# A hybrid streaming layer: the 28 projection tiles of a core's own frames move from the projection into the delta rule's slots

## The diff under test

`project` keeps the 21 whole tiles alone, in the order kr/gates, two ckv, k, v, two ckv. The 28 own tiles form groups of up to three that share one PSUM bank (`fill_ps`, taken from the delta rule's eight, whose phases now rotate through seven single banks instead of four pairs). `FILL_STEPS` says how many of their 448 products TensorE does at which place of which slot: 192 in slots -2 and -1 (cq and q), the others in slots 0 to 5 (z_g and z_m). Their weights stay in the projection's ring of three tiles: three tiles are loaded in the projection, the others by SyncE in the slots, in order with its other transfers. The results are no longer stored to DRAM: ScalarE copies cq, z_g and z_m into place, VectorE convolves q out of PSUM. Each own frame is scaled once, on the input side (`hn_own`). The up-weights and ckv are loaded in slot 6, into the room of the ring. GpSimd's masks and decay products stand where they stood; only its wait for cq is another.

```diff
 def tile_order():
-    whole = [("bakr", 0)] + [("ckv", j) for j in range(C_TILES)] + [("k", j) for j in range(HEADS)] + [("v", j) for j in range(HEADS)]
-    own = [("cq", j) for j in range(C_TILES)] + [("q", j) for j in range(HEADS)] + [("zg", j) for j in range(HEADS)] + [("zm", j) for j in range(HEADS)]
...
+    ckv = [("ckv", j) for j in range(C_TILES)]
+    return [("bakr", 0)] + ckv[:FRONT - 1] + [("k", j) for j in range(HEADS)] + [("v", j) for j in range(HEADS)] + ckv[FRONT - 1:]
+GROUPS = [("cq", 0, 3), ("cq", 3, 1)] + [(name, j, min(3, HEADS - j)) for name in ("q", "zg", "zm") for j in range(0, HEADS, 3)]
...
             def load_w(t, u):
                 before = t - RAW // 2
-                if before in nth_whole:
-                    DVE.wait(sp, order(nth_whole[before], 2 * u + 1), "lo")
-                else:
-                    PE.wait(sp, before, "p0")
+                if before >= 0:
+                    DVE.wait(sp, order(before, 2 * u + 1), "lo")
...
+                if t == FRONT:
+                    ACTS.wait(dve, KT - 1, "own")
+                    DVE.done(dve.tensor_tensor(hn_own[:], hn_own[:], rstd_b[:, None, T - OWN_Q:].to_broadcast([P, KT, OWN_Q]), ALU.mult), 0, "own")
...
+BANKS = 7
+FILL_STEPS = {(-2, "start"): 48, (-2, "y"): 16, (-2, "sum"): 48, (-1, "X"): 48, (-1, "P6"): 32}
+MOVED_AT = [(-2, "start"), (-2, "middle"), (-2, "middle"), (-1, "middle"), (-1, "end")]
+for n_slot, (_, _, n_tiles) in enumerate(GROUPS[len(MOVED_AT):]):
+    FILL_STEPS |= {(n_slot, "y"): 2 * n_tiles, (n_slot, "X"): 7 * n_tiles, (n_slot, "Y4"): 7 * n_tiles}
+    MOVED_AT.append((n_slot, "middle"))
...
             def slot(c, live):                       # SyncE
                 if live(c + 3) and c + 3 >= 2:
                     load(c + 3, "k", "v")
+                fill_weights(c, True)
                 if live(c + 2):
                     bounce(c + 2)
                 if c == -2:
                     load_rest()
+                fill_weights(c, False)
...
+            def fill(c, hook):                       # TensorE
+                for _ in range(FILL_STEPS.get((c, hook), 0)):
+                    n, k = divmod(steps[0], KT)
+                    steps[0] += 1
...
+                    if k == 0 and n == first and g:
+                        group_moved(pe, g - 1)
+                    if k % HK == 0:
+                        weights_loaded(pe, early, t, k // HK)
+                    last = pe.matmul(group_bank(g)[:, n - first], early.w_raw[:, raw(t, k // HK), k % HK], early.hn_own[:, k, OWN_Q - w:],
+                                     start=(k == 0), stop=(k == KT - 1))
...
+                fill(c, "start")
                 if now:
                     for g in G2:
                         heads("kS", c, keys(c), S, g, [(DVE, c - 1, f"S{g}")])
...
+                fill(c, "y")
                 if now:
                     for g in G2:
                         heads("y", c, Yc, R[:, c % 2], g, [(DVE, c, f"Y5_{g}"), (ACTS, c, "Y6"), (DVE, c, f"R{g}")])
...
+                fill(c, "sum")
                 if c == -2:
                     query_sum()
                 for name, at_slot in QUERY_SLOT.items():
                     if name in pairs and at_slot == c:
                         query_pair(pairs.index(name))
+                fill(c, "X")
                 if mid:
                     act(m, "Yx")
                     for g in G2:
                         turn("X", m, Ym, g)
                     pool(m, "C4")
                     for g in G2:
                         heads("P4_", m, C4, Ym, g)
+                    fill(c, "Y4")
...
+                    fill(c, "P6")
                     dve(m, "Y5_1")
                     corner("P6", m, Lm[:, :, 0:64], Ym[:, :, 64:])
```

More of the change, by code:

```diff
@@ new lines, with __init__ @@
+FILL = [(name, first + i) for name, first, count in GROUPS for i in range(count)]
+GROUP_END = [sum(count for _, _, count in GROUPS[:g + 1]) for g in range(len(GROUPS))]
+OWN_Q = OWN + PRE
+RAW, HK = 6, KT // 2
+FIRST_COLUMN = {"q": 0, "k": HEADS * P, "v": 2 * HEADS * P, "zg": Z_G0, "cq": CQ0, "ckv": CKV0, "zm": Z_M0}
+class Early:
+    def __init__(self, space):
+        self.hn_own = space.sb_right("hn_own", [P, KT, OWN_Q])
+        self.w_raw = space.sb_right("w_raw", [P, RAW, HK, P])
+        self.w_in = [space.sem(f"w_in{u}") for u in range(RAW)]
@@ L148, in project, with raw, weights_loaded, load_weights @@
+def raw(t, u):
+    return (2 * t + u) % RAW
+def weights_loaded(eng, early, t, u):
+    eng.wait_ge(early.w_in[raw(t, u)], 16 * ((2 * t + u) // RAW + 1))
+def load_weights(eng, early, a, t, u, n=P):
+    src = a["w_bakr"] if t == 0 else a["w_tiles"][t - 1]
+    eng.dma_start(early.w_raw[:, raw(t, u), :, 0:n], src[:, HK * u:HK * u + HK]).then_inc(early.w_in[raw(t, u)], 16)
+def project(nc, a, d, par, ident, out, stored, mix, early, g_all, g_hi, g_lo, beta, eg, egl, edl, eg_in, egl_in):
     tiles = ORDER
-    whole = [t for t, (kind, _) in enumerate(tiles) if kind in WHOLE_KINDS]
@@ L150, in project @@
-    nth_whole = {t: f for f, t in enumerate(whole)}
-    conv = [t for t, (kind, _) in enumerate(tiles) if kind in "qkv"]
+    N = len(tiles)
+    conv = [t for t, (kind, _) in enumerate(tiles) if kind in "kv"]
     nth_conv = {t: n for n, t in enumerate(conv)}
[L153 to L157, removed]
+    SPLIT, XS, QUARTERS = 4, 3, 4
@@ L160, in project @@
     W = TOKEN_TILES * HEADS
-    OWN_Q = OWN + PRE
     with ExitStack() as ctx:
@@ L209, in project @@
         size = lambda t: BAKR if t == 0 else P
[L210 to L220, removed]
         def order(f, q):
             return FRONT * q + f if f < FRONT else QUARTERS * f + q
-        SPLITS = {order(f, q): (f, q) for f in range(len(whole)) for q in range(QUARTERS)}
+        SPLITS = {order(f, q): (f, q) for f in range(N) for q in range(QUARTERS)}
         def split_used(eng, n):
@@ L324, in high @@
             def high(f, q):
-                t, n, i = whole[f], size(whole[f]), order(f, q)
-                loaded(act, t, q // 2)
+                n, i = size(f), order(f, q)
+                weights_loaded(act, early, f, q // 2)
                 split_used(act, i - SPLIT)
-                ACTS.done(act.copy(w_hi[:, i % SPLIT, :, 0:n], raw_quarter(t, q)[:, :, 0:n]), i, "hi")
+                ACTS.done(act.copy(w_hi[:, i % SPLIT, :, 0:n], raw_quarter(f, q)[:, :, 0:n]), i, "hi")
             act.wait_ge(par_in, 16)
@@ L453, in _ @@
             for t in range(N):
-                f = nth_whole.get(t)
-                if f is not None and FRONT - 1 <= f and f + 1 < len(whole):
+                if FRONT - 1 <= t and t + 1 < N:
                     for q in range(QUARTERS):
[L457 to L462, removed]
-                    DVE.done(dve.memset(pre[:, u, 0:PRE], 0.0), sum(1 for x in conv if x < t and x in nth_whole), "zero")
-                    own(sum(1 for x in conv if x < t and x in nth_whole), "zero")
+                        low(t + 1, q)
                 move(t)
-                if t == whole[4]:
+                if t == FRONT:
+                    ACTS.wait(dve, KT - 1, "own")
+                    DVE.done(dve.tensor_tensor(hn_own[:], hn_own[:], rstd_b[:, None, T - OWN_Q:].to_broadcast([P, KT, OWN_Q]), ALU.mult), 0, "own")
+                if t == FRONT + 2:
                     ACTS.wait(dve, 0, "beta")
@@ L519, in _ @@
             for t in range(FRONT, N):
-                f = nth_whole.get(t)
-                if t < FRONT + ASIDE:
-                    DVE.wait(pe, 0, f"var{t - FRONT}")
-                else:
-                    DVE.wait(pe, acc_before(t), "e0")
-                if f is not None:
-                    if acc_before(t) in nth_whole:
-                        DVE.wait(pe, nth_whole[acc_before(t)], "e1")
-                    for k in range(KT):
-                        if k % QK == 0:
-                            DVE.wait(pe, order(f, k // QK), "lo")
-                        for c in range(2):
-                            terms(t, f, c, k)
-                else:
-                    n = frames(t)
-                    ACTS.wait(pe, KT - 1, "own")
-                    for k in range(KT):
-                        if k % HK == 0:
-                            loaded(pe, t, k // HK)
-                        last = pe.matmul(acc_of(t)[:, 0:n], w_raw[:, raw(t, k // HK), k % HK], hn_own[:, k, OWN_Q - n:], start=(k == 0), stop=(k == KT - 1))
-                    PE.done(last, t, "p0")
-                if t == whole[3]:
+                for c in range(2):
+                    if t == FRONT:
+                        DVE.wait(pe, 0, f"var{c}")
+                    else:
+                        DVE.wait(pe, acc_before(t), f"e{c}")
+                for k in range(KT):
+                    if k % QK == 0:
+                        DVE.wait(pe, order(t, k // QK), "lo")
+                    for c in range(2):
+                        terms(t, c, k)
+                if t == FRONT + 1:
                     pe.wait_ge(bakr_back, 16)
```

(77 more changed lines are left out.)

318 lines of the change are left out of this document (164 added, 154 removed).

## What the kernel has to compute

```python
h = rmsnorm(x, ln_in_w) @ w_in
qkv, z_g, b_g, a_g, cq, ckv, kr, z_m = split(h)
q, k, v = split(silu(causal_conv4(qkv, conv_buf)))
o_g, new_ssm = gated_delta_rule(l2norm(q), l2norm(k), v, g(a_g), sigmoid(b_g), ssm0)   # 8 heads, 128 x 128 state
o_g = rmsnorm(o_g, gdn_norm_w) * silu(z_g)
c_kv = rmsnorm(ckv, kv_norm_w)                                                         # 512 latents
o_m = latent_attention(rmsnorm(cq) @ w_q_up, c_kv, rope(kr)) * silu(z_m)               # block-causal, 8 heads
y = rmsnorm(x + concat(o_g, o_m) @ w_out)
```

## The kernel as it stood

| what | us |
|---|---|
| time, median of 3 runs | 1163.3 |
| the profiled execution: span of its slowest core (the profile has no other time of it) | 1163.4 |
| spans of the 8 cores | 1144.0 to 1163.4 |
| TensorE busy in all | 1037.9 (89%) |
| TensorE busy between 150 and 540 us | 390.0 |
| own tiles in the projection: idle of TensorE while one waited for its weights | 3.0 |
| first instruction of the delta rule | 599.2 |
| first instruction of the latent stage | 910.5 |

### Its profile

The page is one execution under the profiler, slowest core; times in us unless marked ns, Lnnn a source line. Parts: engine busy times, 40 slices in busy tenths (PEclk is TensorE's granted clock), DMA queues, the critical chain, the costliest instruction groups (busy, mean ns, idle before and its releaser), DMA issues. The chain is left out here.

```text
span 1163.4 us, 15691 instructions; the slowest of 8 cores (1144.0 to 1163.4 us)
## 1 busy us (share of the span) xinstructions
PE 1037.9 (89%) x6284; PEld 906.8 (78%) x6284; DVE 524.8 (45%) x996; ACT 315.2 (27%) x777; POOL 186.3 (16%) x117
## 2 busy tenths in 40 slices
PE   5989999999999999999955888888998759999896
PEld 4757888888888888888844877887888648886895
DVE  5874123444433333344214677777665672222112
ACT  5731021211111111111014355545542342222001
POOL 4630000000000000000013444444212250000000
PEclk9989999999999999999977889998999779999998
DMA  6338333343444333423465643522110741000682
GB/s 219 126 90 236 93 94 93 93 132 109 122 136 134 97 93 93 132 93 110 138 160 126 178 83 95 140 66 66 39 37 1 172 145 77 1 1 1 228 295 59
DMA packets 75367, 128.02 MB, mean 110 GB/s; under 512 B 17792, under 2 KB 50624, under 8 KB 72992
## 3 DMA queue, kind: packets, MB, share of 16 engines
q1 hardware_dynamic: 63680, 114.04, 35.0%
q10 hardware_dynamic: 11616, 12.99, 3.1%
HBM read 110.71 MB, written 15.20 MB: 108 GB/s over the span
## 5 line engine op out<-in xcount | busy, mean ns | idle before, releaser
L495 PE MATMUL proj_acc<-proj_hn_hi,proj_w_hi 128*128 128x512 f32 (+1 forms) x672 | 266.4, 396 | 20.2 <-DVE proj_w_lo L385 13.5
L495 PE MATMUL proj_acc<-proj_hn_lo,proj_w_hi 128*128 128x512 f32 (+1 forms) x672 | 264.2, 393 | 0.0
L495 PE MATMUL proj_acc<-proj_hn_hi,proj_w_lo 128*128 128x512 f32 (+1 forms) x672 | 263.9, 393 | 0.0
L385 DVE TENSOR_TENSOR proj_w_lo<-proj_w_raw,proj_w_hi 128x512 fp32r<-128x512 f32 (+1 forms) x84 | 71.0, 853 | 245.1 <-ACT proj_w_hi L328 245.1
L495 PEld LDWEIGHTS proj_acc<-proj_hn_hi,proj_w_hi 128*128 128x128 f32 (+1 forms) x672 | 126.1, 188 | 50.5 <-issue 15.5
L495 PEld LDWEIGHTS proj_acc<-proj_hn_hi,proj_w_lo 128*128 128x128 f32 (+1 forms) x672 | 126.0, 188 | 28.6 <-issue 0.9
L495 PEld LDWEIGHTS proj_acc<-proj_hn_lo,proj_w_hi 128*128 128x128 f32 (+1 forms) x672 | 126.1, 188 | 27.5 <-issue 0.8
L328 ACT CAST proj_w_hi<-proj_w_raw 128x512 fp32r<-128x512 f32 (+1 forms) x84 | 50.5, 611 | 270.1 <-PE proj_acc L495 211.9
L539 PEld LDWEIGHTS proj_acc<-proj_hn_own,proj_w_raw 128*128 128x128 f32 x832 | 100.5, 195 | 4.5 <-issue 3.2
L539 PE MATMUL proj_acc<-proj_hn_own,proj_w_raw 128*128 128x133 f32 (+1 forms) x832 | 101.2, 283 | 3.0 <-DMA proj_w_raw<-in_w_tiles 3.0
L311 POOL COPY proj_tails<-proj_region 128x3 f32<-128x3 f32 x24 | 4.5, 186 | 491.4 <-DVE proj_region L418 491.4
(11 more groups left out here) (290 smaller groups left out, 1567.0 us busy)
## 6 DMA issues: line engine op xcount, KB each, us to landing
proj_w_raw<-in_w_tiles SPq DMA_DIRECT2D x96, 512.0 KB, 8.2
mixo_ring<-in_w_out_tiles SPq DMA_DIRECT2D x14, 1024.0 KB, 6.7
proj_region<-in_xT SPq DMA_DIRECT2D x16, 512.0 KB, 4.3
gdn_Lrep<-scratch_blocks SPq DMA_DIRECT2D x16, 512.0 KB
scratch_k<-proj_act_out ACTq DMA_DIRECT2D x8, 512.0 KB, 8.2
scratch_v<-proj_act_out ACTq DMA_DIRECT2D x8, 512.0 KB, 7.1
gdn_kv<-scratch_k SPq DMA_DIRECT2D x8, 512.0 KB, 6.3
gdn_kv<-scratch_v SPq DMA_DIRECT2D x8, 512.0 KB, 7.8
```

The costliest lines, as they stand in the source:

```text
L385: DVE.done(dve.tensor_tensor(w_lo[:, i % SPLIT, :, 0:n], raw_quarter(t, q)[:, :, 0:n], w_hi[:, i % SPLIT, :, 0:n].bitcast(F32), ALU.subtract),
L495: last = pe.matmul(acc_of(t, c)[0:n, :], w[:, i, k % QK, 0:n], h[:, k, cut(c)], start=(k == 0 and j == 0), stop=(k == KT - 1 and j == 2))
```

## Expected

The prediction took TensorE to bound the kernel: 1163.3 - 101 (projection) + 60 (delta rule: 102 of moved multiplies - 23 - 15 of filled idle time - 4 of clock) = 1122 us, 8 times in 10 between 1102 and 1148 us.

## On the chip

Slower: a run takes 0.67% more time than it did.

| | before | after |
|---|---|---|
| median, us (15 runs each) | 1169.3 | 1176.4 |
| ratio after to before, 95% interval | | 1.0067 [1.0044, 1.0091] |
| the profiled execution, us (span of its slowest core) | 1163.4 | 1175.4 (1173.6) |
| TensorE busy | 1037.9 (89%) | 1052.9 (90%) |

The change makes the kernel 0.7% slower, about 8 us, where 41 us less were forecast. (Some executions of either kernel run at a lower clock on one die; the ratio leaves them out, the medians don't.)

What follows compares the result with a forecast made beforehand.

Steps and rivals of the forecast that it cites:

- TensorE bounds the kernel, and the delta rule leaves it idle: Whole kernel: TensorE is the bound, without gaps in the projection, but busy only 246 of 311 us in the delta rule.
- The projection shortens by 101 us: Projection: 28 own tiles leave; 26 save 3.65 us each, plus 3 us for a weight wait and 3 us for an earlier start.
- 23 of the prologue's 31 idle us are filled: Delta rule before 680 us: moved multiplies fill 23 of 31 idle us, as 9 MB of weights meet DMA engines at 0.62.
- VectorE's convolution of q costs nothing there: Delta rule, slots -2 and -1: the prediction has no term for this work on VectorE.
- 15 of 21.7 idle us between 680 and 830 us are filled: Delta rule, 680 to 830 us: TensorE is idle for 21.7 us, of which moved multiplies fill 15.
- A steadier TensorE gets back 4 us of clock: Delta rule: with TensorE steadier, the granted clock gives back some 4 us.
- The latent, attention and output stages stay: Stages other than projection and delta rule: no change in time.
- The strongest way to the other side: Delta rule: moved tiles await weights, delaying TensorE and block transfers; no idle filled, growth 102 + 20 us, ending near 1185 us.
- slower: Whole kernel: slower than before by over 0.3%, chance 0.07.

## Afterwards

### Why the prediction was wrong

The prediction was 1122 us, from 1163.3 - 101 + 60; measured was a ratio of 1.0067, which on 1163.3 is 1171. The main cause: TensorE reached the moved tiles before their weights were there and stood for 31.4 us in the slowest core, so that new idle time took the place of the old. With the 12 KB of convolution state loaded first, leaving out the weights' loads and waits took the kernel from 0.9923 to 0.9675 of the kernel before, 29 us; on cores at full clock 26.8 us up to slot 5 went with the waits and 8.5 us with the loads themselves, by one profile each, of two chips. The weights are late mostly because SyncE, in order, issues them behind the block transfers of the same slot, into a ring of three tiles: so it was for five of the six waits of the slowest core, 23.8 of the 31.4 us, with the DMA engines at 0.06 to 0.15 before the issue. That the order is what counts was tried for the last two tiles of the prologue alone: with their weights issued before the blocks, the prologue became 8.8 us shorter. For slots 0 to 5 it is read from the traces. The sixth wait, 7.6 us, fell where the DMA engines were full. Two smaller causes stand beside it: the late 12 KB themselves, 17 us, and a lower TensorE clock, about 8 us. The three sizes add up to 54 us, more than the miss of 49; they overlap, as each has an uncertainty of 4 to 7 us and the runs that end a wait also changed the clock.

Step by step:

- **TensorE bounds the kernel, and the delta rule leaves it idle.** Right. Without weights to wait for and with the state first, the delta rule up to slot 5 took 304.1 us on cores at full clock against 253.1 before, for 102 us of added products. So 51 us were taken up, more than the 42 that I had counted: idle time fell by 39 us, from 55.5 to 16.1, and the other 12 us are the clock's: the delta rule's own products became 16 us shorter, and the moved ones took 107 us, not 102.
- **The projection shortens by 101 us.** Right in size: over the cores, the last projection product starts at 494.1 us instead of 593.4, 99 us earlier.
- **23 of the prologue's 31 idle us are filled.** This step failed, and it is most of the miss: I had the prologue grow by 44 - 23 = 21 us, and it grew by 63 in the slowest cores, 57 in the mean. Idle time there went from 28.7 to 33.4 us. I had noted that 9 MB of weights meet DMA engines that are 0.62 busy, and had turned this into a discount of 8 us. But the share of a stretch says nothing on the order of its transfers: in the changed kernel the engines were 0.15 busy from 575 to 603 us while the next weights were not yet asked for, and 1.02 busy after it while TensorE stood. With the state loaded first and the weights of two tiles put before the block transfer, the 8.4 us of idle time in front of their products went.
- **VectorE's convolution of q costs nothing there.** I didn't price it at all. It stands in front of the mean of the query squares in VectorE's order, and waits for a transfer that is last in its queue; TensorE waited 14.6 us for a bank that VectorE would have freed. Moving that one transfer to the front took 17 us off, 15 of them in these stages on cores at full clock.
- **15 of 21.7 idle us between 680 and 830 us are filled.** Nearly: slots 0 to 5 grew by 233.9 - 186.6 = 47 us for 58 us of products, where I had about 43; on cores at full clock 11 us of that go when TensorE doesn't wait for weights.
- **A steadier TensorE gets back 4 us of clock.** Wrong in sum. The delta rule's own products did become shorter, from 197.5 to 188.0 us in the mean over cores up to slot 5. But the moved products took 118.7 us in the mean, not 102: 114 and 115 on two cores that were never at 0.81, where some of them followed a wait and ran at the halved clock (1.2 GHz), and 123 to 125 on the four that were at 0.81, where 96 records took 13.6 us instead of 11.3. Without weights to wait for, and at full clock, they took 106 to 108. With zeros as own frames the same program was at 1.00 outside of waits, and 8 us faster; part of that lies behind the delta rule, where zeros went through the output product.
- **The latent, attention and output stages stay.** Nearly. From slot 6's first product to the end it was 306.9 us before and 311.4 after, in the mean over cores; on the six cores that kept the full clock there it was 308.6. The other two were at 0.81 for 72 and 84 us of the output product.

The strongest way to the other side that I had named was half right: the moved tiles do wait for their weights and hold up TensorE. But I had the block transfers behind the weights in the queue, and it was the weights that stood behind the blocks; and slots 0 to 5 did fill idle time. I gave "slower" 0.07. I could have seen it in the diff: `fill_weights(c, False)` comes after `bounce(c + 2)`, and the last two tiles of slot -1 can't be in a ring of three.

Open: how much of the 26.8 us would go with a better order of the transfers alone, and how the 8.5 us of volume would split; how much of the 8 us of clock belongs to the moved products; and why the clock falls in some executions and for some pairs only. The total with two tiles' weights before the blocks has an interval that reaches the one of the kernel with the state first alone, so its 3 us aren't shown.

### What to carry to other kernels

Before work is moved into another stage's idle time, list for each part of it what it reads, which instruction issues that transfer, and what stands before it in the same in-order queue; a discount on DMA share doesn't replace this, as the engines can be at 0.15 and the data late all the same. An operand of 12 KB at the end of a queue can cost 17 us, twice what moving 25 MB of weights did, if an engine that others wait for needs it. And the clock of moved products can be lower than where they came from, behind a wait (0.5) or in a dense stretch (0.81): here that was 17 us on 102 in the mean over cores.

### What was not expected of the hardware

TensorE had a granted clock of 0.81 for tens of us at a stretch without a gap (core 1 of the changed kernel, 575 to 600 us):

```profile
575.00:600.00 25.00, 25.00 (x186) 25.00 (x185) 14.46 (x33) 5.24 (x14) 9.04 (x5) 0.81 0.05 8
```

It came in pairs of neighbouring cores: 0 and 1 with 4 and 5 in this execution, and 6 and 7 for 72 and 84 us towards its end; 6 and 7 (146 and 149 us) in that with two tiles' weights before the blocks, 4 and 5 (160 us each) in that with no weights loaded. And it ended at the same distance from its start whatever TensorE did: begun at 500 to 502 us it was over by 662 us in all five kernels that had it there, and from 683 to 842 us in another spell. Core 4 of the kernel with no weights loaded, without a gap before, was back at 1.00 after 661 us with TensorE still 90% busy:

```profile
580.00:661.00 81.00, 81.00 (x621) 79.57 (x621) 44.89 (x123) 28.68 (x96) 26.35 (x12) 0.81 0.19 47
661.00:700.00 39.00, 35.12 (x321) 34.06 (x321) 24.30 (x62) 17.26 (x56) 13.14 (x6) 1.00 0.25 57
```

In the projection the changed kernel's TensorE was just as gap-free at 1.00 for 320 us, with products of 512 columns in three terms; the moved products are plain float32 products of 133 columns. Whether it depends on the kind of product isn't shown. With zeros as own frames no core of the profile had it. With own frames in the weights' place as well, four cores had it for 153 to 156 us.
